# The tokens' slot positions before three weight splits on VectorE, in a decoder layer with a mixture of experts

### What does this kernel compute?

```python
def hier_moe(h, w_grp, b_grp, w_exp, b_exp, w1, w3, w2):
    ...
    grp_prob = jax.nn.softmax((t @ w_grp + b_grp).astype(jnp.float32), axis=-1)
    g_p, g_idx = lax.top_k(grp_prob, 1)
    exp_logits = (t @ w_exp + b_exp).astype(jnp.float32).reshape(n_tok, N_GROUPS, EXPERTS_PER_GROUP)
    sel = jnp.take_along_axis(exp_logits, g_idx[:, :, None], axis=1)[:, 0]
    e_val, e_idx = lax.top_k(sel, TOP_K)
    e_w = jax.nn.softmax(e_val, axis=-1) * g_p
    ...
    for e in range(N_EXPERTS):
        hid = jax.nn.silu(t @ w1[e]) * (t @ w3[e])
        out = out + gate[:, e:e + 1] * (hid @ w2[e])
    return out.reshape(bsz, s, d)
```

### What was edited?

Two edits on DVE. The last three instructions of the position chain move up to follow the rest of it directly. The lo splits 1 to 3 of expert 0's w1 move from the middle of that chain to behind it. No instruction is added or removed.

```diff
             link(V.tensor_scalar(cnt[:, 1, :], count, float(P), None, ALU.is_gt))
-            for k in range(1, 4):
-                moe_lo(i0, 0, c0, k)
             for k in (2, 3):
...
                 link(V.tensor_reduce(pos_rel[:, k, :], rt[:, 9, :, :], AX_X, ADD))
 
+            link(V.tensor_tensor(pos_two[:, 0, :], pos_rel[:, 0, :], pos_rel[:, 1, :], ALU.min))
+            link(V.tensor_tensor(pos_two[:, 1, :], pos_rel[:, 0, :], pos_rel[:, 1, :], ALU.max))
+            V.tensor_copy(pos_i[:, :, :], pos_two[:, :, :]).then_inc(s("pos_known"), 1)
+            for k in range(1, 4):
+                moe_lo(i0, 0, c0, k)
+
             def sel_lo(n, h):
...
-            link(V.tensor_tensor(pos_two[:, 0, :], pos_rel[:, 0, :], pos_rel[:, 1, :], ALU.min))
-            link(V.tensor_tensor(pos_two[:, 1, :], pos_rel[:, 0, :], pos_rel[:, 1, :], ALU.max))
-            V.tensor_copy(pos_i[:, :, :], pos_two[:, :, :]).then_inc(s("pos_known"), 1)
             sel_lo(0, 0)
             sel_lo(1, 1)
```

### Where does the old version spend its time?

One profiled execution on the slowest core, in us unless ns is written; L12 is line 12 of the kernel. 1 busy time (PEld: TensorE's weight loads), 2 busy tenths in 40 slices (PEclk: granted clock), 3 DMA queues, 4 the chain that ended last, 5 costly groups with the idle time before them and its releaser, 6 DMA issues.

```text
span 831.9 us, 9771 instructions
## 1 busy us (share of the span) xinstructions
PE 765.8 (92%) x3515; PEld 636.9 (77%) x3515; DVE 574.2 (69%) x679; ACT 450.0 (54%) x534; POOL 50.2 (6%) x81
## 2 busy tenths in 40 slices
PE   3999999999999999999999959399999999999950
PEld 3888888888888888888888857388888888888840
DVE  5526465335479747596554678399999999999956
ACT  5322225123456245664322446288888888888842
POOL 4000100000000000000000005000000000000022
PEclk9999999999999999999999959699999999999995
DMA  9612698633321333214237008889999999999936
GB/s 311 251 64 101 232 355 298 253 102 102 101 102 52 127 101 102 102 51 152 102 102 252 1 21 314 336 315 389 417 418 417 420 409 418 417 417 399 344 132 222
DMA packets 51042, 191.71 MB, mean 230 GB/s; under 512 B 3512, under 2 KB 6192, under 8 KB 42560
## 3 DMA queue, kind: packets, MB, share of 16 engines
q1 hardware_dynamic: 42976, 148.65, 47.2%
q0 software_dynamic: 7936, 42.58, 14.2%
q10 hardware_dynamic: 96, 0.03, 0.0%
HBM read 176.56 MB, written 30.41 MB: 249 GB/s over the span
## 4 chain that ended last, share of the span: by engine, by line
PE 81%; issue 9%; DMA 5%; DVE 2%; POOL 1%; ACT 1%; SPq 0%; DVEq 0%; POOLq 0%; ACTq 0%
PE ps L1259 26%; PE ps L1261 26%; PE ps L1260 26%; PE ps L1421 2%; DMA spread_rows<-ta,pos_i 2%; DMA raw<-in_w_in_dram 1%; POOL spread_rows L439 1%; DMA td<-spread_rows 1%; PE ps L1429 1%; DMA expert_rows<-td 1%; DMA raw<-expert_rows,pos_i 1%; DVE m L1238 0%; DVE m L970 0%; DVE h_lo L869 0%; DVE h_lo L979 0%
## 5 line engine op out<-in xcount | busy, mean ns | idle before, releaser
L820 DVE TENSOR_TENSOR w_lo<-raw,w_hi 128x1024 fp32r<-128x1024 f32 (+1 forms) x275 | 328.8, 1220 | 186.1 <-ACT w_hi L496 179.4
L496 ACT ACTIVATE w_hi<-raw 128x1024 fp32r<-128x1024 f32 (+1 forms) x275 | 288.1, 1059 | 231.3 <-PE ps L1261 228.6
L1259 PE MATMUL ps<-w_hi,h_hi 128*128 128x512 f32 x448 | 177.5, 396 | 2.0 <-DVE h_lo L1146 1.4
L1259 PE MATMUL ps<-h_hi,w_hi 128*128 128x512 f32 x448 | 175.3, 391 | 3.1 <-DVE h_lo L869 3.1
L1261 PE MATMUL ps<-h_hi,w_lo 128*128 128x512 f32 x448 | 175.0, 391 | 0.0
L1260 PE MATMUL ps<-h_lo,w_hi 128*128 128x512 f32 x448 | 175.0, 391 | 0.0
L1261 PE MATMUL ps<-w_hi,h_lo 128*128 128x512 f32 x448 | 174.9, 391 | 0.0
L1260 PE MATMUL ps<-w_lo,h_hi 128*128 128x512 f32 x448 | 174.8, 390 | 0.0
L1259 PEld LDWEIGHTS ps<-h_hi,w_hi 128*128 128x128 f32 x448 | 84.6, 189 | 21.1 <-DVE h_lo L869 3.3
L1259 PEld LDWEIGHTS ps<-w_hi,h_hi 128*128 128x128 f32 x448 | 84.5, 189 | 19.0 <-DVE h_lo L1146 1.7
L1261 PEld LDWEIGHTS ps<-h_hi,w_lo 128*128 128x128 f32 x448 | 84.5, 189 | 17.8
(11 more groups left out here) (223 smaller groups left out, 573.0 us busy)
## 6 DMA issues: line engine op xcount, KB each, us to landing
raw<-in_moe_w_dram SPq DMA_DIRECT2D x96, 1024.0 KB, 7.2
raw<-in_w_in_dram SPq DMA_DIRECT2D x28, 1024.0 KB, 5.1
expert_rows<-tc POOLq DMA_DIRECT2D x15, 512.0 KB, 7.9
td<-spread_rows POOLq DMA_DIRECT2D x14, 512.0 KB, 8.1
raw<-in_w_b_out_dram SPq DMA_DIRECT2D x4, 1024.0 KB, 4.9
raw<-in_w_o_dram SPq DMA_DIRECT2D x4, 1024.0 KB, 5.4
m<-in_x_dram SPq DMA_DIRECT2D x4, 512.0 KB, 5.2
raw<-in_w_a_out_dram SPq DMA_DIRECT2D x2, 1024.0 KB, 24.7
```

The source lines that it names most:

```text
L496: nc.scalar.activation(w_hi[:, dst_slot, 0:cols_n, :], src, ACT.Copy).then_inc(hi_made, 1)
L820: V.tensor_tensor(w_lo[:, slot, 0:n, :], src, w_hi[:, slot, 0:n, :], SUB).then_inc(lo_made, 1)
L1259: T.matmul(o, a_hi, b_hi, start=start, stop=False)
```

### How long did it take before?

| what | us |
|---|---|
| time, median of 3 (833.75 to 838.48) | 833.82 |
| profiled execution, its own time | 833.5 |
| its span | 831.9 |
| PE busy | 765.8 (92%) |
| DVE busy | 574.2 (69%) |
| ACT busy | 450.0 (54%) |
| POOL busy | 50.2 (6%) |

### Faster or slower?

Change in run time: -0.35%.

The median is 830.87 us against 833.47 us before (20 runs of each). The ratio is 0.9965, with a 95% interval of 0.9949 to 0.9981: the kernel is 1.6 to 4.3 us faster. The profiled execution took 830.12 us, its span is 828.6 us.

A forecast was written before the change was run, and what follows sets the result against it. The prediction took TensorE's 12.9 us wait for the first block from DRAM as the bound, at most falling to 9.4. It counted 1.8 us of the 3.5 us shift: 833.8 - 1.8 = 832.0 us, range 830.2 to 834.2.

The forecast's parts named there:

- What bounds the stretch: Before the first block read back from DRAM: TensorE idles 12.9 us for positions, eight indirect stores and block load, not DVE.
- DVE and TensorE lose nothing by the later splits: Moved splits end near 502.6, where the position chain ended; DVE reaches the first gathered half's split (502.54) as before.
- How much of the 3.5 us arrives: At TensorE's wait for the first block: 1.8 us of the 3.5 us shift gained, because transfers share the DMA engines.
- The stores start 3.5 us earlier: Three lo splits, 3.50 us, leave the front of the positions; these come at about 499.1 and stores start 3.5 us earlier.
- The refilled gaps: DMA engines at 510 to 513 and 501 to 504: filling their free time gives 2.3 us back, less the later start.
- The strongest case against: Two 1 MB weight loads among the first stores delay their landing; block 1.5 us later, 835.3 us; no own chance given.

### Why was the prediction right in direction and short in size?

**The cause of the gain.** The kernel took 830.87 us instead of 833.47 because the token positions are known 3.4 us earlier, so the eight indirect stores of token rows are issued earlier (the first by 3.4 us, the last by 2.6 us, counted from the routing result), and so TensorE's wait for the first block read back from DRAM shrinks, from 12.9 to 9.1 us in the two profiles. With the positions alone put back behind the splits the gain was gone (833.66 us, against 832.32 us for the kernel before on the same chip). With all but two weight loads held back until the stores had landed there was no wait to shorten, and the change was worth nothing (821.97 us without it, 822.53 us with it, five executions each).

**What bounds the stretch: right.** I said TensorE idles there for one chain (positions known, stores to DRAM, load of the block) and not for the work of DVE, the engine that makes the weight splits. All three parts are in that chain after the change too, and holding back the competing weight loads removed the wait and 1.3% of the time (821.97 against 832.32 us).

**DVE and TensorE lose nothing by the later splits: right.** I said the three moved splits would end where the position chain ended before, so the next work of DVE would start as before. The lo split of the first gathered half ran at 503.17 after the change; counted from the routing result that is 10.20 us against 10.19 us before. ScalarE still kept DVE waiting ahead of the second half (1.97 us against 1.88). TensorE's waits beside the block's are unchanged, 4.9 and 2.1 us.

**How much of the 3.5 us arrives: too low.** The step was the term "1.8 us of the 3.5 us", half of the shift, since the transfers share the DMA engines. The medians differ by 2.6 us, the ratio's centre is 2.9 us, and with at most 4.19 MB of weight loads ahead of the last store in both kernels, where the times scatter least, the change was worth 3.05 us (828.61 to 825.56). The measured interval, 1.6 to 4.3 us, does include 1.8, so the miss is in the best estimate. What I had left out is that the stores also race with the weight loads issued from 510 on, which do not wait for the stores: the first of them was issued 18.3 us after the routing result in both kernels. By 519 us the stores had moved 3.43 MB instead of 2.81, out of nearly the same total.

**The stores start 3.5 us earlier: right for the issue, not for the transfers.** The first store was issued 3.4 us earlier, but by 505.5 us none of its bytes had moved, where 0.39 MB had moved before, and by 510 us the stores were behind (0.82 MB against 2.03). They got ahead from 510 to 519 us (2.61 MB against 0.78), where the stores of the kernel before had run dry. By 511 us 2.10 MB had moved, which is what its first four stores carry; GpSimd stood 4.07 us in the issue of the fifth, and from 511 to 515 us no byte of a store moved. After the change a long issue came too (3.25 us), but only at the seventh store, with 1.67 MB of stores moved from 511 to 515 us. The late first bytes show in both other pairs, too: by 510 us 0.84 MB against 1.79 with all but two weight loads held back, and 0.89 against 1.86 with all but four.

**The refilled gaps: right in kind, wrong in their sum.** I counted gaps at 510 to 513 and at 501 to 504 as room given back, 2.3 us. The first was filled (DMA share 0.48 before, 1.00 after). The second was not (0.74 before, 0.63 after): all that moved in it were weights. GpSimd's first two stores took 1.74 and 1.91 us to issue, where they had taken 1.04 and 0.98, but that this kept their bytes out of the gap is not shown.

**The strongest case against: a real cost, but outweighed.** I feared that the two weight loads, moved among the first stores, would push the block 1.5 us later than before. It came 3.76 us earlier. With the splits late and the positions late as well, the kernel was 1.3 us slower than before (interval 0.1 to 2.5 us). That is the price of the late loads by itself; that the full change pays the same price out of the positions' gain is likely but not shown. With all further loads held back the two ate the whole shift of the last landing (the block's load issued at 519.55 us with the change and 519.11 us without), which is why a price for the sharing belonged in the sum.

**A rule that bears on it.** The Trainium skill, page "DMA: Bandwidth & Descriptors", section "Queues, rings and completion order", says that each DMA engine takes turns, a packet at a time, between the queues that have work. By it, as an estimate for packets of like size, a store that meets a queued weight load gets about half of the engine until one of them is done, whatever the order of issue. The traces agree in the main: in 516 to 519 us of the kernel before the stores' queue moved 0.63 MB and the weights' 0.59, and in 519 to 522 us of the changed kernel 0.62 and 0.63 MB; in 519 to 522 us of the kernel before it was less even, 0.78 and 0.46 MB. Across the four profiles in which no load was held back, 1 MB of weights ahead of the last store went with about 2.3 us of wait. I knew that the engines are shared but priced it as a tax on the shift. With the loads behind the fourth held back the kernel before took 828.61 instead of 833.86 us, and with those behind the second 821.97 instead of 832.32: it is a race, where the loads issued before the last store has landed count.

**What stays open.** The share of the 3.05 us that comes from an earlier issue and the share that comes from the filled DMA window were not separated, and no run took away GpSimd's long issue, which may have made the hole. Why the first store's bytes wait until after 505.5 us is open as well. That part of the shift is worth a part of the gain was not shown either: with one split behind the chain instead of three the ratio was 0.9995 (0.9978 to 1.0011).

### What carries over to other kernels?

When an engine waits for data that went out to DRAM and comes back, price the chain in bytes as well as in time: count what other queues issue until its last transfer has landed. An earlier issue need not be an earlier transfer: look for when the bytes move, and for what stands in the queues then. Holding back the bulk loads until the urgent transfers have landed can be worth more than reordering the producer (here 10.4 us between the medians, by one wait of SyncE, against 3 us for the reordering). Where the times of one kernel spread by several us, the wait in a single trace is one sample: compare medians.

### What did the runs show of the hardware that was not expected?

Indirect stores that GpSimd issues in 0.95 us took 1.7 to 4.1 us now and then, always while DVE ran weight splits, whose two inputs both lie in SBUF. In the kernel before it was the fifth store (GpSimd's timeline, then DVE's):

```profile
508.07 4.07 POOL L439 DMA_INDIRECT spread_rows<-td,pos_i  x1 [0.30 <-issue]
```

```profile
507.83 4.64 DVE L820 TENSOR_TENSOR w_lo<-raw,w_hi 128x1024 fp32r<-128x1024 f32 x4
```

After the change it was the first, the second and the seventh (3.25 us at 509.44, while DVE split from 508.38 to 513.17). In the kernel before with all weight loads behind the first two held back the long issue stayed (3.58 us at 509.90), so those loads are not its cause. But some issues that lie wholly inside a run of splits were short (0.95 us at 511.75 in the kernel before with all but four loads held back, splits from 508.28 to 513.09), and spans on GpSimd are rough. No run took the splits away, so this is a coincidence in time and not a shown cause. The Trainium skill, page "SBUF — State Buffer", section "SBUF: two separate sides", describes a lock between VectorE and GpSimd on a shared pair of ports, taken also by VectorE operations with two SBUF inputs against a GpSimd operation that reads SBUF; the coincidence is of that kind, and no run here tests it.
